# Experts: ten of a tile's twelve products as three split products, down's hi parts in rows of X

### Which function is being tuned?

```python
for e in range(N_EXPERTS):            # 16 experts, DE = 256
    act = jax.nn.silu(t @ w_gate[e]) * (t @ w_up[e]) * gates[:, e:e + 1]
    y = y + act @ w_down[e]           # w_gate, w_up: 1024 x 256, w_down: 256 x 1024
```

### What does the change do?

`KS` goes from 4 to 6, so `K0` from 4 to 2: six of the eight steps of gate and up are split products, two are float32 matmuls. With the four of down, ten of twelve are split. The hi buffer of the rows grows from 4 to 6 steps and moves, and the hi parts of down move from the region at WF to rows of X, since the hi parts of gate and up now take 3072 of the 4096 values per partition there.

```diff
-        hgT_hi = nc.alloc_sbuf_tensor_at("XT_hi", [P, 4, P], F32R, offset=X_at + 4 * 7296)
+        hgT_hi = nc.alloc_sbuf_tensor_at("XT_hi", [P, 6, P], F32R, offset=X_at + 4 * 10368)
+        down_hi_at = nc.alloc_sbuf_tensor_at("WD_hi", [P, 2, D], F32R, offset=X_at + 4 * 8192)
...
-        KS = 4
+        KS = 6
         K0 = KD - KS
...
         wgu_hi = e_hi[:, 0:2 * KS * DE].rearrange("p (g k c) -> p g k c", g=2, k=KS)
-        wd_hi = e_hi[:, 2048:4096].rearrange("p (k n) -> p k n", k=2)
+        wd_hi = down_hi_at[:, :, :]
```

### What does the profiler show before the change?

The page is one execution under the profiler, slowest core; times in us unless marked ns, Lnnn a source line. Parts: engine busy times, 40 slices in busy tenths (PEclk is TensorE's granted clock), DMA queues, the critical chain, the costliest instruction groups (busy, mean ns, idle before and its releaser), DMA issues.

```text
span 2490.7 us, 30107 instructions
## 1 busy us (share of the span) xinstructions
PE 2275.3 (91%) x11196; PEld 1793.1 (72%) x11196; DVE 1411.5 (57%) x2155; ACT 1129.4 (45%) x1768; POOL 467.8 (19%) x494
## 2 busy tenths in 40 slices
PE   8999687998999983999999997999899999997998
PEld 5777455764777763777877886887777877886886
DVE  4577467326777756367327775354457426775354
ACT  5222377223556654565443434245556353435142
POOL 1047334111223322211220000002211230000000
PEclk9999899999999995999999999999999999999999
DMA  6200110123999875101120013013111110003012
GB/s 198 98 35 1 68 68 1 11 102 147 370 396 381 342 269 221 43 26 34 34 53 14 11 35 135 34 51 102 36 35 34 35 45 22 11 34 136 34 51 93
DMA packets 148397, 239.56 MB, mean 96 GB/s; under 512 B 45232, under 2 KB 101808, under 8 KB 136368
## 3 DMA queue, kind: packets, MB, share of 16 engines
q1 hardware_dynamic: 138304, 221.07, 25.2%
q0 software_dynamic: 8928, 16.80, 1.8%
q10 hardware_dynamic: 1040, 0.00, 0.0%
HBM read 212.13 MB, written 41.42 MB: 102 GB/s over the span
## 4 chain that ended last, share of the span: by engine, by line
PE 49%; ACT 5%; DVE 5%; issue 2%; POOL 1%; DMA 0%; POOLq 0%; ACTq 0%; DVEq 0%; SPq 0%
PE ps L105 12%; PE ps L107 12%; PE ps L106 12%; PE ps L95 4%; PE ps L1914 2%; PE ps L508 1%; PE ps L1895 1%; PE ps L1896 1%; PE ps L1898 1%; PE ps L1897 1%; PE ps L1899 1%; DVE sm L2478 1%; PE ps L1791 1%; DVE xn L2475 1%; DVE PTa L2492 1%
## 5 line engine op out<-in xcount | busy, mean ns | idle before, releaser
L106 PE MATMUL ps<-WT_lo,HT_hi 128*128 128x512 f32 x832 | 328.1, 394 | 0.0
L107 PE MATMUL ps<-HT_hi,WF_lo 128*128 128x512 f32 x800 | 316.1, 395 | 0.0
L105 PE MATMUL ps<-HT_hi,WU_hi 128*128 128x512 f32 x704 | 286.8, 407 | 14.0 <-DVE H_lo L2280 7.7
L106 PE MATMUL ps<-H_lo,WU_hi 128*128 128x512 f32 x704 | 277.9, 395 | 0.0
L105 PE MATMUL ps<-W_hi,HT_hi 128*128 128x512 f32 x512 | 205.1, 401 | 8.8 <-DVE MIX_lo L2463 5.9
L985 POOL TENSOR_TENSOR WF_lo<-WF,WU_hi 128x1024 fp32r<-128x1024 f32 x44 | 114.7, 2607 | 473.0 <-ACT WU_hi L1250 473.0
L107 PE MATMUL ps<-W_hi,MIX_lo 128*128 128x512 f32 x512 | 201.7, 394 | 0.0
L106 PEld LDWEIGHTS ps<-WT_lo,HT_hi 128*128 128x128 f32 x832 | 159.2, 191 | 32.2 <-issue 0.5
L107 PEld LDWEIGHTS ps<-HT_hi,WF_lo 128*128 128x128 f32 x800 | 152.8, 191 | 32.9
L1436 ACT ACTIVATE xn<-ps,sm 128x1024 f32<-128x1024 f32 x64 | 71.4, 1116 | 223.8 <-DVE sm L2479 223.8
L105 PEld LDWEIGHTS ps<-HT_hi,WU_hi 128*128 128x128 f32 x704 | 135.1, 192 | 47.2 <-POOL WF_lo L985 8.6
(11 more groups left out here) (448 smaller groups left out, 5531.8 us busy)
## 6 DMA issues: line engine op xcount, KB each, us to landing
WT<-in_w_gate SPq DMA_DIRECT2D x31, 1024.0 KB, 7.3
WT<-in_w_up SPq DMA_DIRECT2D x31, 1024.0 KB, 10.4
MIX<-in_w_down SPq DMA_DIRECT2D x31, 1024.0 KB
WF<-in_w_in SPq DMA_DIRECT2D x48, 512.0 KB, 3.9
WT<-in_w_out SPq DMA_DIRECT2D x6, 2048.0 KB, 7.9
H<-in_x SPq DMA_DIRECT2D x16, 512.0 KB, 8.0
h_dram<-H SPq DMA_DIRECT2D x16, 512.0 KB, 2.6
H<-h_dram SPq DMA_DIRECT2D x16, 512.0 KB, 10.5
```

The source lines that it names most:

```text
L105: pe.matmul(o, lh, rh, start=(i == 0), stop=False)
L106: pe.matmul(o, lh, rl, start=False, stop=False)
L107: mm = pe.matmul(o, ll, rh, start=False, stop=(i == last))
```

### How long did it take before?

| what | value |
|---|---|
| time, median of 3 runs | 2489.04 us (2488.17 to 2498.23) |
| profiled execution, its own time | 2492.47 us |
| its span | 2490.7 us |
| PE busy / DVE / ACT / POOL | 2275.3 / 1411.5 / 1129.4 / 467.8 us |
| the experts' split products run | 613 to 917 us from the span's start |
| windows of 20 us between 620 and 920: PE busy | 20.00 in each |
| same windows: DVE busy, ACT busy | 12.72 to 15.91, 9.85 to 13.52 |
| same windows: granted clock, DMA share | 1.00 in each, 0.73 to 1.00 |

### Faster or slower?

New time over old: 1.0093, so slower.

| | before | after |
|---|---|---|
| time, median | 2490.97 us (4 runs, 2488.17 to 2498.23) | 2516.2 us (4 runs, 2514.03 to 2522.72) |
| ratio to before | | 1.0093, 95% interval 1.0072 to 1.0113 |
| profiled execution: time, span | 2492.47, 2490.7 us | 2514.03, 2512.2 us |
| first and last silu of the 31 tiles | 616.8 and 917.3 us | 618.1 and 946.2 us |
| mean period of a tile (difference / 30) | 10.02 us | 10.94 us |

The account below looks back on a forecast made before the run. TensorE bounds the experts before; after, a loop through VectorE sets the pace: 1.3 + 1.4 - 1.9 = +0.8 us a tile, +25 us over 30 tiles, giving 2514 us, 8 times in 10 between 2502 and 2524.

Parts of the forecast that it names:

- The slack: In the tile loop, between the end of lo of the rows and the first split matmul: 1.9 us.
- VectorE's term: In the tile loop, three subtractions of 1.5 times the width add 0.5 + 0.5 + 0.25 = 1.3 us.
- TensorE's term: In the tile loop, six more split matmuls behind the wait add 6 x 0.236 = 1.4 us.
- The sum: Per tile of the experts, 1.3 + 1.4 - 1.9 = +0.8 us, a period near 10.9 us; +25 us over 30 tiles.
- VectorE's own work: In a tile of the experts, about 9.1 us, staying below the period.
- TensorE's idle time: In a tile after the change, over 1 us, waiting for VectorE.
- The moved buffers: The new places of the buffers were to cost nothing.
- the size of the saving: On TensorE, two float32 steps turned into split ones free 0.38 us a tile, 12 us over 31 tiles.
- the way to the other side: Tile loop shorter than read, slack covers both additions, TensorE's 12 us come through: 2477 us; faster by over 0.5% had 0.04.

### Why was the prediction right, and what it missed?

The main cause of the 25 us: before the change TensorE was full in the experts and took 10.05 us a tile; after it, a loop of dependences takes 10.90 us a tile, and TensorE idles in it for about 1 us (30.6 us over the 31 tiles), waiting for VectorE's last lo part. A lo part is an operand minus its rounded hi part. The loop is silu, silu times up, the turned rows, lo of gate and up, lo of the rows, the split matmuls, and the next silu.

**The slack.** I had read 1.9 us between the end of the lo of the rows and the first split matmul. After the change 0.06 us of it are left. Two runs show that it is there. With a subtraction of 1.35 us, whose result nobody reads, added to VectorE in this loop, the kernel before stayed at 2492.3 us (ratio 0.9995, 0.9982 to 1.0008), and 0.65 us of slack were left. With TensorE's six more matmuls but VectorE's old widths it stood at 2491.69 us (0.9986, 0.9974 to 0.9998). Neither half alone makes the kernel slower; together they do.

**VectorE's term, +1.3 us.** Two subtractions went from 2.35 to 3.42 us, one from 0.69 to 0.95: 1.33 us. The Trainium skill, "VectorE: DVE Perf Modes", section "The TRN2 errata", gives (N + 151) / 0.96 ns for a float32 tensor_tensor addition of N elements. Worked out from that formula, a subtraction would take, as an estimate, 1757 ns for 1536 elements and 957 ns for 768. The trace agrees with this estimate: 1752 and 951 ns on average.

**TensorE's term, +1.4 us.** From the first split matmul to silu it was 867.06 - 864.02 = 3.04 us and is 869.96 - 865.54 = 4.42 us: 1.38 us.

**The sum.** 1.33 + 1.38 - (1.92 - 0.06) = 0.85 us a tile, which is what these tiles show (10.05 to 10.90 us). Over 30 intervals that is 25.5 us. In the profiled runs the experts became 28.9 - 1.3 = 27.6 us longer: 1.1 us more because the first interval before was only 8.97 us, and 1.0 us more because some intervals after reach 11.25 us. The program behind the experts was 7 us shorter in that execution of the kernel after, at a mean granted clock of 0.969 against 0.966 over the span. The forecast was 2514 us, the median 2516.2. The four executions after lie 8.7 us apart, so that the match came out as close as 2.2 us is in part luck.

**VectorE's own work.** I had put it at 9.1 us a tile. The instructions of the tile after the change add up to 8.9 us; either is below 10.90, so VectorE is not full, as said. TensorE's idle time I had put at over 1 us; the trace has 0.94 us in the tile shown and 0.99 on average.

**The moved buffers.** I said they cost nothing. With the move alone the kernel took 2494.23 us, ratio 0.9986 (0.9971 to 1.0002).

**That the wait and not the work costs** is shown by a reordering. With every operand and instruction of the change kept, but TensorE's six hi times hi matmuls ahead of the wait for the lo parts, the mean period fell from 10.94 to 9.98 us and the time to 2489.37 us (ratio to before 0.9984, 0.9966 to 1.0001).

**What missed: the size of the saving.** I had put what two float32 steps turned into split ones free on TensorE at 0.38 us a tile, 12 us in all. The busy time of the four float32 steps, 3.59 us from 860.44 us on, includes the fill of the last matmul, and the 2.60 us of the split steps hold a first distance of 0.31 us where the later ones are 0.23. The starts in the timeline before tell the cost:

```profile
863.88 0.39 PE L1694 MATMUL ps<-ident,X 128*128 128x128 f32 x2
...
864.33 0.39 PE L1686 MATMUL ps<-WK_hi,MIX_lo 128*128 128x512 f32 x1
...
865.02 0.39 PE L1686 MATMUL ps<-WK_hi,MIX_lo 128*128 128x512 f32 x1
```

Four float32 steps are 863.88 - 860.44 = 3.44 us, 0.86 each, and a split step is 865.02 - 864.33 = 0.69 us. That is 0.17 us saved a step, 0.34 a tile, 10 us in all. A TensorE without gaps shows it: the period is 10.05 us before and 9.69 with the reordering and lighter loads.

**What missed: the way to the other side.** I had written that, if the slack covered both additions, TensorE's saving would come through, 2477 us. It does not come through whole. With the loop opened by the reordering, the mean period stops at 9.98 us and not at TensorE's 9.69, because the loads of the weights then fill the DMA engines (share 0.99 at 381 to 390 GB/s) and ScalarE waits up to 1.6 us for the up weights; these waits reach TensorE in part, by way of VectorE's lo parts. With 0.5 MB less loaded per tile and the reordering the period is 9.69 us and the time 2480.99 us (ratio 0.9962, 0.9945 to 0.998), 9 us below the kernel before. The same lighter loads do next to nothing for the change in its own order (2515.97 us, period 10.90 us). The sign was in the profile before: windows with a DMA share of 1.00 beside a full TensorE, and ScalarE waiting 22.0 us in all for the up weights from 640 to 900 us. After the change three limits bear on a tile, the loop at 10.9 us, the loads at about 10 and TensorE at 9.7, and I had priced only the first and the last.

### What carries over to other kernels?

Before lengthening an engine's work that is "not the bottleneck", find the loop from one tile to the next and read its slack: the gap between the end of the last preparation and the start of what waits for it, here 1.9 us. Add to it everything that grows on the loop, on both sides of the wait, since two additions that are each hidden can cost together. What needs only early operands should be issued ahead of the wait for the late ones; and when one limit is taken away, look for the next in the shares of the DMA engines before promising the gain.

The Trainium skill, "Perfetto Trace Analysis", section "Optimizing Scalar/DVE Operations", advises breaking up instructions when VectorE is not saturated but causes gaps on another engine. VectorE was busy for 38 to 40 of 50 us here while TensorE waited for it, which is that case; the run with the six matmuls ahead of the wait cured it from TensorE's side, and no run here breaks VectorE's instructions up.

### What did the runs show of the hardware?

The spread between executions of one kernel goes with the mean granted clock of TensorE over the span. Of the 31 executions of the kernel before on one chip, the fastest took 2482.11 us at 0.970 and the slowest 2498.55 us at 0.962, and the nine at 0.962 lie between 2496.46 and 2498.55. The four of the kernel after took 2514.03 us at 0.969, 2515.32 at 0.968, 2517.07 at 0.966 and 2522.72 at 0.965. That is about 2 us for each 0.001, so a difference of 5 us between two single executions says little until their clocks are compared. The period of a tile, read where the clock is 1.00, is steadier: 10.02, 10.02 and 10.03 us in three kernels with the same work on TensorE.

With starts as the measure, a float32 step of 128x512 costs TensorE 0.86 us and a split step of three float32r matmuls 0.69, so the split pays only 0.17 us a step. For it VectorE spends 1.33 us on two more steps, 0.67 us a step.

One core alone moved 380 to 410 GB/s in the windows of 20 us from 640 to 800 us before the change, at a DMA share of 0.97 to 1.00.
